# Block 0's back projection: one engine instead of two makes the low parts of the weight units

## What was changed

GpSimd makes the low parts of all 56 units of this stage, in their order, and VectorE makes none. The semaphore of VectorE's share (`split_ready`) goes; TensorE and SyncE wait for `lo_ready` in its place. The operation, its operands, the slots, the loads and the order of everything else are the same.

```diff
-SPLIT = range(1, 40, 2)
...
-                if n - 4 in SPLIT:
-                    sp.wait_ge(split_ready, SPLIT.index(n - 4) + 1)
...
-            def low_part(m, s, count=1):
+            def low_part(m, s):
 
                 pool.wait_ge(hi_ready, 4 * m + s - 3)
-                nc.gpsimd.tensor_sub(w_lo[:, s, :], raw[:, s, :], w_hi[:, s, :].bitcast(fp32)).then_inc(lo_ready, count)
+                nc.gpsimd.tensor_sub(w_lo[:, s, :], raw[:, s, :], w_hi[:, s, :].bitcast(fp32)).then_inc(lo_ready, 1)
...
             for n in range(UNITS):
                 tile = T_BACK1 + n // 2
-                if n not in SPLIT:
-                    low_part(tile // 2, 2 * (tile % 2) + n % 2, 2 if n + 1 in SPLIT else 1)
+                low_part(tile // 2, 2 * (tile % 2) + n % 2)
...
             def wait_unit(n):
 
                 m, p = tile_at(T_BACK1, n // 2)
-                if n in SPLIT:
-                    pe.wait_ge(split_ready, SPLIT.index(n) + 1)
-                else:
-                    pe.wait_ge(lo_ready, 4 * m + 2 * p + n % 2 - 3)
+                pe.wait_ge(lo_ready, 4 * m + 2 * p + n % 2 - 3)
...
-            def split_low(n):
-
-                tile = T_BACK1 + n // 2
-                s = 2 * (tile % 2) + n % 2
-                dve.wait_ge(hi_ready, 4 * (tile // 2) + s - 3)
-                signal(V.tensor_sub(w_lo[:, s, :], raw[:, s, :], w_hi[:, s, :].bitcast(fp32)), split_ready, SPLIT.index(n) + 1)
...
                     half_done(1)
-                    split_low(11)
                     read_half(1)
                     low_sum("S2 7:8")
-                    split_low(13)
                     sum_planes("S4 0:4")
                     sum_planes("S4 4:8")
                     half_done(2)
-                    split_low(15)
                     read_half(2)
```

More of the change, by code:

```diff
@@ L342, in block_kernel @@
         planes_summed, sum_cut, sums_ready, parts_taken = sem("planes_summed"), sem("sum_cut"), sem("sums_ready"), sem("parts_taken")
-        split_ready = sem("split_ready")
         pool_in, pool_done = sem("pool_in"), sem("pool_done")
@@ L1776, in _ @@
                     cut_pairs(0, UK)
-                    split_low(3)
                 dve.wait_ge(acc_taken, T_POOL + 2 * n + 2)
@@ L1791, in _ @@
                 if g == 0:
-                    split_low(5)
                     cut_pairs(UK, 12)
@@ L1798, in _ @@
                     sum_planes("S2 4:7")
-                    split_low(1)
                     for of in CUT[:4]:
                         low_sum(of)
-            split_low(7)
             cut_pairs(12, KT)
@@ L1809, in take_sevens @@
                     read_half(0)
-                    split_low(9)
                     sum_planes("S2 7:8")
@@ L1821, in take_sevens @@
                     half_done(2)
-                    split_low(15)
                     read_half(2)
                     low_sum("S1 0:4")
-                    split_low(17)
                     low_sum("S1 4:8")
                     half_done(3)
-                    split_low(19)
                     read_half(3)
                     low_sum("S4 0:4")
-                    split_low(21)
                     low_sum("S4 4:8")
@@ L1835, in take_sevens @@
                         half_done(h)
-                        split_low(4 * h + 7)
                         read_half(h)
-                        if h < 8:
-                            split_low(4 * h + 9)
                     half_done(9)
```

## The program it belongs to

```python
def first_block(x, w_in, b_f, conv_w, pool_w, pool_scale, w_out, ln_g, ln_b):
    for l in range(DEPTH):                                   # DEPTH is 1
        proj = jnp.einsum('bsd,de->bse', x, w_in[l])
        ...
        y = jnp.concatenate([y_att, y_conv, y_pool], axis=-1)     # 512 x 2048
        y = jnp.einsum('bse,ed->bsd', y, w_out[l])                # the back projection, 2048 x 2048
        x = layer_norm(DEEPNORM_ALPHA * x + y, ln_g[l], ln_b[l])
    return x

def reference(...):
    x = first_block(x, ...)
    return second_block(x, ...)
```

## The kernel as it stood

| | before |
|---|---|
| median of three runs | 1705.33 us (1704.49 to 1705.99) |
| the profiled execution's own time | 1708.51 us |
| its span in the profile | 1707.0 us |
| TensorE (PE) matmuls, busy | 1682.1 us, 99% of the span |
| VectorE (DVE) busy | 902.1 us, 53% |
| GpSimd (POOL) busy | 712.0 us, 42% |
| ScalarE (ACT) busy | 665.3 us, 39% |
| low parts by GpSimd (L510) | 280, 688.3 us, mean 2463 ns |
| low parts by VectorE (L1765) | 20, 33.6 us, mean 1678 ns, from 668.7 to 785.0 us; shortest 1224, longest 3311 ns |

### One profiled run, no edit

The page is one execution under the profiler, slowest core; times in us unless marked ns, Lnnn a source line. Parts: engine busy times, 40 slices in busy tenths (PEclk is TensorE's granted clock), DMA queues, the critical chain, the costliest instruction groups (busy, mean ns, idle before and its releaser), DMA issues.

```text
span 1707.0 us, 21773 instructions
## 1 busy us (share of the span) xinstructions
PE 1682.1 (99%) x7902; PEld 1378.8 (81%) x7902; DVE 902.1 (53%) x1373; ACT 665.3 (39%) x917; POOL 712.0 (42%) x304
## 2 busy tenths in 40 slices
PE   9999999999999979999999999999999999999997
PEld 7888888888888868788888888888668888888886
DVE  6323321222353464878661745648789844566226
ACT  6434433444222214535652333334453545462120
POOL 4433343333344343455743434334236333325451
PEclk9999999999999999999999999999999999999999
DMA  6323323322467673665554343433223222218432
GB/s 238 113 91 93 93 86 93 96 90 89 163 248 295 249 267 115 216 238 185 161 187 119 128 136 87 136 109 113 63 74 99 87 74 77 85 60 274 125 95 99
DMA packets 67360, 232.31 MB, mean 136 GB/s; under 512 B 7336, under 2 KB 7592, under 8 KB 66000
## 3 DMA queue, kind: packets, MB, share of 16 engines
q1 hardware_dynamic: 59184, 206.33, 36.8%
q10 hardware_dynamic: 8096, 24.88, 4.2%
HBM read 205.93 MB, written 25.25 MB: 135 GB/s over the span
## 4 chain that ended last, share of the span: by engine, by line
PE 87%; DVE 7%; DMA 5%; SPq 1%; issue 0%; ACT 0%; DVEq 0%; ACTq 0%
PE bank L560 85%; DMA probs<-in_stream 3%; PE bank L564 2%; DMA sums_dram<-probs 2%; DVE bias L1688 1%; DVE probs L1689 1%; DVE bias L1687 1%; DVE probs L1686 1%; DVE w_lo L1765 1%; SPq L424 1%; SPq L417 0%; DVE feats L1551 0%; DMA raw<-in_stream 0%; DVE wide L1783 0%; DVE probs L1551 0%
## 5 line engine op out<-in xcount | busy, mean ns | idle before, releaser
L510 POOL TENSOR_TENSOR w_lo<-raw,w_hi 128x1024 fp32r<-128x1024 f32 x280 | 688.3, 2463 | 955.5 <-ACT w_hi L1045 955.4
L560 PE MATMUL bank<-planes_hi,w_hi 128*128 128x512 f32 (+1 forms) x1776 | 695.6, 392 | 0.9 <-ACT planes_hi L1090 0.5
L560 PE MATMUL bank<-planes_hi,w_lo 128*128 128x512 f32 (+1 forms) x1776 | 685.5, 386 | 0.0
L560 PE MATMUL bank<-planes_lo,w_hi 128*128 128x512 f32 (+1 forms) x1776 | 684.8, 386 | 0.0
L1045 ACT ACTIVATE w_hi<-raw 128x1024 fp32r<-128x1024 f32 x302 | 320.4, 1061 | 874.4 <-PE bank L560 738.6
L560 PEld LDWEIGHTS bank<-planes_hi,w_hi 128*128 128x128 f32 x1776 | 334.0, 188 | 84.6 <-issue 17.5
L560 PEld LDWEIGHTS bank<-planes_hi,w_lo 128*128 128x128 f32 x1776 | 333.9, 188 | 67.8
L560 PEld LDWEIGHTS bank<-planes_lo,w_hi 128*128 128x128 f32 x1776 | 334.1, 188 | 66.8 <-issue 1.0
L560 PE MATMUL bank<-w_hi,planes_hi 128*128 128x512 f32 x368 | 144.2, 392 | 1.0 <-DVE w_lo L1765 1.0
L560 PE MATMUL bank<-w_hi,planes_lo 128*128 128x512 f32 x368 | 143.3, 389 | 0.0
L560 PE MATMUL bank<-w_lo,planes_hi 128*128 128x512 f32 x368 | 143.2, 389 | 0.0
(11 more groups left out here) (332 smaller groups left out, 1652.8 us busy)
## 6 DMA issues: line engine op xcount, KB each, us to landing
raw<-in_stream SPq DMA_DIRECT2D x273, 512.0 KB, 3.6
raw<-sums_dram SPq DMA_DIRECT2D x32, 512.0 KB, 3.8
bias<-in_stream SPq DMA_DIRECT2D x16, 512.0 KB, 5.3
probs<-in_stream SPq DMA_DIRECT2D x16, 512.0 KB, 6.9
sums_dram<-bias SPq DMA_DIRECT2D x16, 512.0 KB, 3.1
sums_dram<-probs SPq DMA_DIRECT2D x16, 512.0 KB, 4.9
h_rows<-feats ACTq DMA_DIRECT2D x4, 1024.0 KB, 7.0
feats<-in_x_t SPq DMA_DIRECT2D x7, 512.0 KB, 8.8
```

Source lines behind the costliest of these rows:

```text
L510: nc.gpsimd.tensor_sub(w_lo[:, s, :], raw[:, s, :], w_hi[:, s, :].bitcast(fp32)).then_inc(lo_ready, count)
L560: return nc.tensor.matmul(o, a, b, start=start, stop=stop, skip_group_check=onto)
```

## Forecast, written ahead of the run

TensorE was taken to bound the kernel; waits of 1.0 + 1.93 = 2.9 us and 1.2 us of clock gave up to 4.1 us, with 0.3 us taken off for a short wait: 1701.5 us, range 1700.2 to 1705.2.

## On the chip

The kernel needs nearly the same time, 0.27% more.

| | before | after |
|---|---|---|
| median | 1705.66 us, 20 runs (1704.27 to 1711.80) | 1710.63 us, 20 runs (1706.16 to 1715.04) |
| ratio to before | | 1.0027, 95% interval 1.0018 to 1.0036 |
| profiled execution, its span | 1708.51, 1707.0 us | 1715.04, 1713.3 us |
| VectorE busy | 902.1 us | 884.8 us |
| GpSimd busy | 712.0 us | 766.1 us |

The kernel became slower by 0.27%, 4.6 us (0.0027 x 1706; the medians differ by 5.0 us). VectorE lost 20 operations that took 33.6 us, but its busy time fell by only 17.3 us. Both profiles hold a wait of TensorE that ends at about 619 us, ahead of all that the change touches; it was 9.1 us before and 9.4 us after. The profiled execution of after is the slowest of its 20, with a span 6.3 us longer than that of before; 2.2 us of this are there by 643 us of the span, where no low part has moved yet (the first was at 668.7 us).

The account below looks back on a forecast made before the run.

Parts of the forecast that it names:

- Where the time is lost: Between 700 and 730 us TensorE was busy 27.03 of 30 us, VectorE 28.79 us; VectorE is the late engine.
- The gain from unloading VectorE: 20 operations, 33.6 us, leave VectorE; waits of 2.9 us and 1.2 us of clock come back, up to 4.1 us.
- the sums and ScalarE's rounding should then come several us earlier: With five or so operations gone from VectorE between 693 and 722 us, both waits of TensorE vanish, 2.9 us.
- the two waits that were to vanish: TensorE's 1.0 us for VectorE's low parts and 1.93 us ahead of the first product of S2 at 726.63 us.
- GpSimd has to keep up: TensorE makes a unit every 2.73 us, GpSimd a low part in 2557 ns or 2.44 us; 0.3 us taken off.
- The other side, with 1710 us: GpSimd's operation grows to about 3.1 us for some 25 units, TensorE waits 0.35 us each; slower, chance 0.11.
- The clock: Granted clock 0.96 between 700 and 730 us, about 2.4 us at 1.2 GHz; half, 1.2 us, comes back.

## Afterwards

### Why the prediction was wrong

The prediction said 1701.5 us, 3.8 us under the kernel before; the kernel took 1710.63 us, 0.27% above it.

**The main cause of the outcome.** GpSimd's 20 added operations and VectorE's operations on SBUF keep each other waiting. While GpSimd works without a gap (688.66 to 721.08 us in the kernel after), a sum of VectorE that takes 1.23 us takes 3.31 us. VectorE got rid of its share of the low parts and still ended the sums of the activations later: by 5.6 us in the profiles (725.94 against 720.36 us), of which 2.2 us were there ahead of the change and 3.4 us came in its stretch. ScalarE, in program order, stood for these sums in front of weight unit 16, and TensorE waited 7.21 us there in place of 1.93 us. With the odd low parts shortened to 8 columns, VectorE's program unchanged, the same sums took 1.23 us and the kernel 1701.21 us, 0.39% under the kernel before; as changed it was 0.27% above.

**Where the time is lost: right.** The prediction read from the kernel before that, where the change acts, TensorE loses time only between 700 and 730 us, that VectorE is the late engine, and that its lateness comes through ScalarE's order to the weight unit ahead of S2. All of this held, also for the loss: with ScalarE told to round units 16 to 22 ahead of those sums, VectorE's sums were as slow as in the changed kernel (3.3 us), and the ratio to before went from 1.0027 to 0.9998.

**The gain from unloading VectorE: right by itself.** It was put at up to 4.1 us. With the odd low parts shortened to 8 columns, which takes the work from VectorE and gives GpSimd next to none, the gain was 6.7 us (0.39%, with an interval of 0.20% to 0.58%; 5.7 us in the profile of the stretch). The last of the sums then ended 5.2 us sooner than before, counted from the same matmul. That run leaves out part of the low parts, so it shows what the relief is worth and is not a kernel to use.

**The step that failed: "the sums and ScalarE's rounding should then come several us earlier".** The forecast took 33.6 us off VectorE and priced what GpSimd takes on at GpSimd's own time alone; that VectorE's remaining operations would grow was put at nothing. Between 667 us and the end of the last of these sums (S4), the removed low parts had taken 12.5 us (seven operations, 1.22 to 3.31 us), and some 3.8 us of idle time went with them. VectorE's other operations there grew by 19.7 us, those newly held up by 0.6 to 2.2 us each, so the sums came 3.4 us later and not several us earlier. Of the two waits that were to vanish, the one for VectorE's low parts, put at 1.0 us, did, and that was worth 1.9 us; the one ahead of unit 16, put at 1.93 us, grew to 7.21 us, which with its slower restart cost 5.3 us; and the low clock behind it, from which 1.2 us were to come back, cost 1.2 us more. Together that is the loss of 4.6 us. A sign that they would grow lay in the profile before: VectorE's low parts of one shape took from 1224 to 3311 ns.

The Trainium skill, page "SBUF — State Buffer", section "SBUF: two separate sides", states that VectorE and GpSimd share a pair of SBUF ports under an exclusive lock held for a whole instruction, and that a VectorE operation with two SBUF inputs needs it against a GpSimd operation that reads SBUF. The trace agrees: an operation on one column took 2.25 us in place of 0.16 us and ended with GpSimd's, and operations that read one input from PSUM stayed at 0.69 to 0.70 us beside GpSimd's work. It agrees to within 0.3 us: one sum and one low part in turn took 3.34 us, and their times alone (1.23 and 2.40 us) add up to 3.63.

**"GpSimd has to keep up": answered from the wrong stretch.** The prediction took 2.44 us an operation from 790 to 860 us, where GpSimd already made all low parts with VectorE busy 50.57 of 70 us. VectorE's reads of the product halves there are of the kind that is not held up (one input from PSUM, 0.69 us). Between 688 and 721 us, beside VectorE's sums, GpSimd took 2.95 us, more than TensorE's 2.72 us a unit, so it had no gaps any more, and VectorE's four S4 sums had run in such a gap before (713.77 to 723.71 us). GpSimd's rate did not cause the wait by itself: GpSimd was idle for 8.12 us ahead of it. It is the next limit, though. With ScalarE's standstill moved away, GpSimd took 2.83 us a unit, 3.34 us beside VectorE's sums; seven units of TensorE took 22.9 in place of 19.0 us, and nothing was won over the kernel before.

**The other side, with 1710 us: near the time by luck.** As the way to a slower kernel the prediction named that the two engines stretch each other, and gave 1710 us, but as 25 waits of 0.35 us of TensorE for GpSimd's operations. The stretching came; the path did not. The changed kernel had one wait of 7.21 us, made by VectorE's lateness, and none in the stretch for a low part that GpSimd made too slowly. The path that was named shows in other runs, at a few units: at five where ScalarE's standstill was moved away, at three where VectorE kept the odd units 1 to 15. A chance of 0.11 for slower was little for a mechanism whose sign, 3.3 us operations, stood in the profile before.

**The clock: a term of the other sign.** The granted clock was 0.87 from 730 to 760 us in the changed kernel. After its wait of 7.21 us TensorE began a matmul every 0.43 us, its 1.2 GHz level, from 732.2 to 737.9 us, 13 of them, about 13 x 0.2 = 2.6 us; before it was 8 of them behind the 1.93 us wait, 1.6 us. The prediction had 1.2 us of this coming back.

### What to carry to other kernels

Before work goes from VectorE to GpSimd, look at what VectorE still does beside it: an operation with two inputs in SBUF and one of GpSimd run nearly one after the other, so the move can cost VectorE more than it gives, while reads of PSUM go on. Look for it in the spread of durations of one shape, not in the idle column, and count on the worst where GpSimd is left without gaps. When an engine in program order stands for a late result, moving that one step back can take the loss away, until the next limit shows.

### What the runs showed of the hardware that was not expected

- The hindrance goes by whole operations, not by size: one column on VectorE took 2.25 us in place of 0.16 us beside GpSimd, and eight columns on GpSimd 1.20 us in place of 0.20 us beside VectorE.
- With both engines busy all the time they take turns: in the run with units 16 to 18 rounded first, VectorE's four S4 sums took 3.30 to 3.31 us each, while GpSimd's 14 operations took 42.47 us, 3.03 us each in place of 2.40 us. With units 16 to 22 rounded first, both went on in step beside these sums, one operation of each every 3.34 us.
- A wait of TensorE's at about 610 to 620 us, which none of the changes touches, lasted 5.7 to 9.4 us in the six profiles, and the runs of one kernel spread over 6.5 to 12.0 us. What moves either was not tested; single profiles are therefore compared here from a matmul that lies behind that wait.
